# A mixture-of-experts gather by two float32r summands, with the choice matrix stationary

**Profiler page.** One profiled execution on the slowest core, in us unless ns is written; L12 is line 12 of the kernel. 1 busy time (PEld: TensorE's weight loads), 2 busy tenths in 40 slices (PEclk: granted clock), 3 DMA queues, 4 the chain that ended last, 5 costly groups with the idle time before them and its releaser, 6 DMA issues.

```text
span 2697.7 us, 30890 instructions
## 1 busy us (share of the span) xinstructions
PE 2531.7 (94%) x12528; PEld 1351.3 (50%) x12528; DVE 863.9 (32%) x1547; ACT 530.0 (20%) x1050; POOL 250.4 (9%) x193
## 2 busy tenths in 40 slices
PE   7999899997999999978899899989999889999996
PEld 3445446544444445434874586454555445444442
DVE  2234411114332233345543563052102233332233
ACT  1121300212111111133221321083002111111111
POOL 0004200002000000002531352000000110000000
PEclk9999999997999999989999899989999999999998
DMA  5210204203999999930001001002221259999994
GB/s 210 94 63 32 109 0 156 94 31 123 415 396 400 405 405 405 376 125 32 1 32 62 32 1 63 31 1 109 110 77 69 84 233 407 404 394 402 404 405 193
DMA packets 35714, 498.17 MB, mean 185 GB/s; under 512 B 3889, under 2 KB 3889, under 8 KB 5809
## 3 DMA queue, kind: packets, MB, share of 16 engines
q1 hardware_dynamic: 34944, 494.40, 44.8%
q0 software_dynamic: 688, 2.62, 0.3%
HBM read 494.91 MB, written 2.10 MB: 184 GB/s over the span
## 4 chain that ended last, share of the span: by engine, by line
PE 89%; DVE 5%; ACT 3%; POOL 1%; issue 1%; PEldq 0%; DMA 0%; DVEq 0%; PEld 0%; ACTq 0%; POOLq 0%
PE bank L894 16%; PE bank L661 10%; PE bank L913 8%; PE bank L1970 8%; PE bank L850 7%; PE bank L1422 6%; PE bank L2054 4%; PE bank L439 4%; PE bank L1980 3%; PE bank L926 3%; PE bank L927 2%; PE bank L424 2%; PE bank L465 2%; PE bank L1474 2%; PE bank L2147 1%
## 5 line engine op out<-in xcount | busy, mean ns | idle before, releaser
L894 PE MATMUL bank<-weights,arena 128*64 128x512 f32 x2048 | 445.0, 592 | 1.6 <-DVE arena L939 1.6
L894 PEld LDWEIGHTS bank<-weights,arena 128*64 128x64 f32 x2048 | 147.0, 137 | 293.1 <-issue 291.2
L661 PE MATMUL bank<-weights,arena 128*128 128x512 f32 x640 | 277.5, 595 | 3.6 <-DVE arena L1761 1.6
L913 PE MATMUL bank<-weights,arena 128*64 128x512 f32 x1024 | 226.8, 595 | 0.0
L1970 PE MATMUL bank<-arena,weights 128*128 128x512 f32 x512 | 225.5, 596 | 0.8 <-DVE arena L2476 0.8
L850 PE MATMUL bank<-arena 128*128 128x128 bf16 x3072 | 216.0, 222 | 2.6 <-DVEq L1188 2.6
L850 PEld LDWEIGHTS bank<-arena 128*128 128x128 bf16 x3072 | 176.9, 99 | 63.9 <-issue 63.9
L958 DVE TENSOR_TENSOR h<-h,bank 128x512 f32<-128x512 f32 x256 | 174.3, 686 | 102.9 <-PE bank L927 100.2
L661 PEld LDWEIGHTS bank<-weights,arena 128*128 128x128 f32 x640 | 121.9, 191 | 156.8 <-issue 151.0
L1422 PE MATMUL bank<-arena,weights 128*128 128x512 f32 x384 | 167.2, 593 | 1.3 <-DVE arena L337 1.3
L1970 PEld LDWEIGHTS bank<-arena,weights 128*128 128x128 f32 x512 | 96.1, 191 | 114.5 <-issue 113.4
(11 more groups left out here) (369 smaller groups left out, 2879.0 us busy)
## 6 DMA issues: line engine op xcount, KB each, us to landing
weights<-in_moe_w_gate SPq DMA_DIRECT2D x64, 2048.0 KB, 11.4
weights<-in_moe_w_up SPq DMA_DIRECT2D x64, 2048.0 KB, 15.2
weights<-in_moe_w_down SPq DMA_DIRECT2D x64, 2048.0 KB, 10.5
weights<-in_od_w_in SPq DMA_DIRECT2D x11, 2048.0 KB, 8.2
weights<-in_ev_w_in SPq DMA_DIRECT2D x8, 2048.0 KB, 18.0
weights<-in_xa_wk SPq DMA_DIRECT2D x4, 2048.0 KB, 9.1
weights<-in_xa_wq SPq DMA_DIRECT2D x4, 2048.0 KB, 11.6
weights<-in_xa_wv SPq DMA_DIRECT2D x4, 2048.0 KB, 15.3
```

Of the source, the lines that this page charges most:

```text
L661: mm = pe.matmul(bank, t[:, i * P:(i + 1) * P], w[:, c % 4, n * 512:(n + 1) * 512], start=c == 0, stop=c == len(tiles) - 1)
L894: mm = pe.matmul(bank[e * CAP:(e + 1) * CAP, :], self.xsT[:, c, e * CAP:(e + 1) * CAP], wt[:, c, :], start=c == 0, stop=c == KD - 1)
L913: mm = pe.matmul(k.banks[4 + n][e * CAP:(e + 1) * CAP, :], self.hT[:, m, e * CAP:(e + 1) * CAP], wt[:, m, n * 512:(n + 1) * 512], start=m ...
```

**Starting point.**

| what | value |
|---|---|
| median time of 3 runs | 2698.21 us (2697.52 to 2698.45) |
| profiled execution, its own time | 2699.45 us |
| its span | 2697.7 us |
| granted TensorE clock, mean over the span | 0.971 of full |
| TensorE matmul busy | 2531.7 us (94%) |
| VectorE busy | 863.9 us (32%) |
| ScalarE busy | 530.0 us (20%) |
| HBM read | 494.91 MB, 184 GB/s over the span |
| chain that ended last, share of TensorE | 89% |
| of that the gather matmuls (line 850) | 7% |

**Reference program.**

```python
g_sel = argmax(softmax(xf @ w_group + b_group))            # one of 4 groups
top_p, top_i = top_k(softmax(e_logits_of_group), 2)        # two of its 8 experts
gate = g_w * top_p / sum(top_p)
...
xs = x_pad[slot_tok]                                       # gather the tokens of an expert
ys = (silu(xs @ w_gate[e]) * (xs @ w_up[e])) @ w_down[e]   # 1024 -> 512 -> 1024
y = zeros.at[slot_tok].add(ys * slot_w)                    # scatter back, weighted
```

**Modification.** The rows are split into two float32r summands: a rounded part and the rest. They lie in buffers of their own type over the same SBUF. In the gather the choice matrix (now float32r) is the stationary operand, and 512 columns of a summand are the moving one, so that the product has slots on partitions. ScalarE copies the product from PSUM to SBUF, and TensorE transposes it in eight blocks between the two halves of the down matmuls (for the first pair of a layer, right after the gather). VectorE then stores the transposed blocks with the gain as before, and adds all eight scattered tiles ahead of that. The preparation of the summands is one ScalarE copy and one GpSimd subtraction per token tile in place of three and two.

```diff
-        for half in range(2):
-            bank = k.banks[half]
+        for c in range(8):
+            half = c // 4
+            if scattered is not None:
+                self.scatter_one(pe, sg, scattered, c)
+            for j, part in enumerate(self.parts):
+                mm = pe.matmul(k.banks[half], self.S[:, c % 4, :], part[:, c % 4, half * 512:(half + 1) * 512],
+                               start=c % 4 == j == 0, stop=c % 4 == 3 and j == 1)
+            if c % 4 == 3:
+                mm.then_inc(sg.x_full, 1)
+            if c == 1 and hidden is not None:
+                self.turn_hidden(pe, sg, hidden)
+
+    def turn_gathered(self, pe, sg, g):
...
+        for half in range(2):
+            pe.wait_ge(sg.rows_stored, 2 * g + half + 1)
             for a in range(4):
                 c = 4 * half + a
-                if scattered is not None:
-                    self.scatter_one(pe, sg, scattered, c)
-                for i in range(NT):
-                    for j, part in enumerate(self.parts):
-                        mm = pe.matmul(bank[:, a * P:(a + 1) * P], part[:, i, c * P:(c + 1) * P], self.S[:, i, :],
-                                       start=i == j == 0, stop=i == NT - 1 and j == 2)
...
+                mm = pe.transpose(k.banks[half][:, a * P:(a + 1) * P], self.gathered[:, c * P:(c + 1) * P], k.c("ident"))
+            mm.then_inc(sg.xT_full, 1)
...
             mm.then_inc(sg.y_full, 1)
+            if n == 0 and coming is not None:
+                self.turn_gathered(pe, sg, coming)
...
-            dve.wait_ge(sg.x_full, 2 * g + half + 1)
+            dve.wait_ge(sg.xT_full, 2 * g + half + 1)
...
+    def store_rows(self, act, sg, g, half):
+        act.wait_ge(sg.x_full, 2 * g + half + 1)
+        act.activation(self.gathered[:, half * 512:(half + 1) * 512], self.k.banks[half],
+                       ACT.Copy).then_inc(sg.rows_stored, 1)
...
             self.store_hidden(act, sg, g, alone)
+            if not last:
+                self.store_rows(act, sg, g + 1, 0)
             self.store_turned(act, sg, g, alone)
+            if not last:
+                self.store_rows(act, sg, g + 1, 1)
             self.store_down(act, sg, g)
...
-            for half in range(2):
-                if not first:
-                    self.add_scattered(dve, sg, g - 1, range(4 * half, 4 * half + 4))
-                if not last:
-                    self.store_gathered(dve, sg, g + 1, (half,))
+            if not first:
+                self.add_scattered(dve, sg, g - 1)
+            if not last:
+                self.store_gathered(dve, sg, g + 1)
             self.rest_of_down(dve, sg, g)
```

More of the change, by code:

```diff
@@ L227, in __init__ @@
         self.smallbuf = sb("small", small[0].shape[1])
-        with nc.sbuf_tensor("y_parts", [P, 2 * D], F32R) as y, nc.sbuf_tensor("token_of_slot", [P, SEQ], F32R) as t:
-            self.yparts, self.turned = y[:, :], t[:, :]
+        with ExitStack() as shared:
+            word = lambda name, n, dt=F32R: shared.enter_context(nc.sbuf_tensor(name, [P, n], dt))[:, :]
+            self.yparts, self.turned = word("y_parts", 2 * D), word("token_of_slot", SEQ)
+            word("until_x_low", 4096 - 2560, F32)
+            self.xlow = word("x_low", NT * D)
+            word("until_x_high", SPLIT0 - 8192, F32)
+            self.xhigh, self.slot_of_token = word("x_high", NT * D), word("slot_of_token", SEQ)
         self.arena = sb("arena", 20992)
@@ L691, in __init__ @@
         self.x_full = s("x_full")
+        self.rows_stored = s("rows_stored")
+        self.xT_full = s("xT_full")
         self.x_stored = s("x_stored")
@@ L717, in __init__ @@
         self.norm = Norm(k, lambda i: k.h[:, i, :], NT, k.s(f"g_ffn{l}"), self.uT, keep=self.xn)
[L719 to L724, removed]
+        self.parts = [x.rearrange("p (i d) -> p i d", i=NT) for x in (k.xhigh, k.xlow)]
+        self.S = k.slot_of_token.rearrange("p (i s) -> p i s", i=NT)
+        self.gathered = k.at(SPLIT0 + NT * D + SEQ, D)
         self.S2 = k.arena[:, 8704:8960].bitcast(BF16).rearrange("p (i s) -> p i s", i=NT)
@@ L745, in __init__ @@
         self.rexpd, self.rexpd0 = k.reserve("moe_exp_out", 2)
-        self.part, self.part0 = k.reserve("moe_parts", 3 * NT)
-        self.rest, self.rest0 = k.reserve("moe_rests", 2 * NT)
+        self.part, self.part0 = k.reserve("moe_parts", NT)
+        self.rest, self.rest0 = k.reserve("moe_rests", NT)
         self.main = PairSignals(k, "pair")
@@ L841, in gather @@
             self.scatter_ready(pe, sg, scattered)
+        for c in range(8):
[10 more added lines that the diff above has]
+    def turn_gathered(self, pe, sg, g):
+        k = self.k
         for half in range(2):
-            bank = k.banks[half]
+            pe.wait_ge(sg.rows_stored, 2 * g + half + 1)
             for a in range(4):
                 c = 4 * half + a
-                if scattered is not None:
-                    self.scatter_one(pe, sg, scattered, c)
-                for i in range(NT):
-                    for j, part in enumerate(self.parts):
-                        mm = pe.matmul(bank[:, a * P:(a + 1) * P], part[:, i, c * P:(c + 1) * P], self.S[:, i, :],
-                                       start=i == j == 0, stop=i == NT - 1 and j == 2)
[L852 to L855, removed]
+                mm = pe.transpose(k.banks[half][:, a * P:(a + 1) * P], self.gathered[:, c * P:(c + 1) * P], k.c("ident"))
+            mm.then_inc(sg.xT_full, 1)
     def turn(self, pe, sg, g):
@@ L899, in gate_up, with down @@
             mm.then_inc((sg.g_full, sg.u_full)[u], 1)
-    def down(self, pe, sg, g, wait, w, alone=False):
+    def down(self, pe, sg, g, wait, w, alone=False, coming=None):
         k = self.k
@@ L1037, in pe @@
         assert k.W.owed == 0
-        pe.wait_ge(self.part, self.part0 + 3 * NT)
+        pe.wait_ge(self.part, self.part0 + NT)
+        pe.wait_ge(self.rest, self.rest0 + NT)
         self.gather(pe, sg, self.l * PAIRS)
+        self.turn_gathered(pe, sg, self.l * PAIRS)
         def body(pair, g, first, last):
@@ L1050, in body @@
                 self.gather(pe, sg, g + 1, None if first else g - 1, g)
-            self.down(pe, sg, g, wait, w, alone)
+            self.down(pe, sg, g, wait, w, alone, None if last else g + 1)
         self.each(pe, body)
@@ L1062, in again @@
             self.gather(pe, sm, g)
+            self.turn_gathered(pe, sm, g)
             self.gate_up(pe, sm, g, wait, w, alone=True)
@@ L1075, in act @@
         t = self.route_tiles()
[L1077 to L1083, removed]
+        for i in range(NT):
+            act.wait_ge(self.norm.hn, self.norm.hn0 + i + 1)
+            act.activation(self.parts[0][:, i, :], self.xn[:, i, :], ACT.Copy).then_inc(self.part, 1)
         act.wait_ge(self.rexp, self.rexp0 + 1)
@@ L1088, in act @@
         act.activation(t["eexp"], t["ediff"], ACT.Exp).then_inc(self.rexpd, 1)
+        for half in range(2):
+            self.store_rows(act, sg, self.l * PAIRS, half)
         def body(pair, g, first, last):
@@ L1100, in again @@
             sm = self.more
+            for half in range(2):
+                self.store_rows(act, sm, g, half)
             self.silu(act, sm, g, alone=True)
@@ L1251, in pool @@
         k = self.k
[L1252 to L1258, removed]
+        for i in range(NT):
+            pool.wait_ge(self.part, self.part0 + i + 1)
+            pool.wait_ge(k.R.full, self.r0 + 2 * i + 2)
+            pool.tensor_tensor(self.parts[1][:, i, :], self.xn[:, i, :], self.parts[0][:, i, :],
+                               ALU.subtract).then_inc(self.rest, 1)
 class Store:
```

**Outcome.** Run time went down by 1.3%.

The changed kernel takes 2662.61 us (median of 4 runs, 2661.86 to 2663.11), the kernel before, timed beside it, 2698.33 us; the ratio is 0.9868 with a 95% interval from 0.9851 to 0.9885. The span of the profiled execution falls from 2697.7 to 2661.2 us.

A forecast was written before the change was run, and what follows sets the result against it. TensorE was taken as the bound, with the weight stream as limit. 5.5 - 3.7 - 0.9 + 0.45 gave about 1.4 us less per pair, 42 to 50 us over two layers of fifteen gathers: 2653 us, 8 in 10 between 2640 and 2670.

The forecast's parts named there:

- old gather removed: Gather, per pair: eight groups of twelve bf16 matmuls of 128 columns at 0.69 us go, 5.5 us in all.
- float32r gather added: Gather, per pair: sixteen float32r matmuls of 512 columns, priced by the scatter's second matmul at 0.23 us, cost about 3.7 us.
- eight transposes: Gathered rows, per pair: eight fp32 transposes cost 0.88 us, as four take 0.44 us.
- down matmuls broken in two: Down matmuls, per pair: two halves of 3.5 us each, with no extra cost entered in the sum.
- scatter matmuls, no bf16 ahead of them: First scatter matmul after each gather group falls from 0.29 to about 0.23 us; eight times, 0.45 us back per pair.
- TensorE sets the pair: MoE pairs: TensorE is busy the whole 31.30 us, so time off its queue counts directly until the weight stream needs it.
- ScalarE's copies and VectorE's reordered stores: Two extra copies of 0.6 us and the stores run under the down matmul halves, 3.5 us each; no new wait.
- the feared pace of 0.43 us: Strongest way to lose: float32r gather takes 6.9 us, some 2 us more per pair, ending near 2760 us; slower 0.04.
- The possible 1.8 us per pair: Saving per pair perhaps 1.8 us instead of about 1.4, if the long run of equal matmuls streams tighter.
- a possible floor at 30.3 us per pair: Weight stream: 0.97 of 31.3 us is 30.3 us of DMA per pair, above the roughly 29.8 us TensorE would need.
- a hard floor: Weight stream as strict limit on the pairs: only some 30 us gained instead of about 42 to 50 us.
- the first gather of a layer: Start of each MoE layer: this gather stands alone with its copy exposed, and roughly breaks even or gains a little.

**Why the prediction was right in its direction and too large in its sum.**

Foreseen were 2653 us, measured 2662.6: 35.7 us less than before in place of 45. The main cause of the outcome: per pair of experts the gather puts 8192 columns through TensorE in place of 12288, and does so in matmuls of 512 float32r columns, at which float32r is as fast per column as bf16. Its matmuls fell from 5.52 to 3.65 us per pair. With three bf16 summands in the new order the kernel took 2719.6 us; with the two float32r summands in the old order, at 128 moving columns, 2753.0 us; with both, 2662.6 us, against 2696.1 to 2698.3 us before. The gain needs both.

Point by point, per pair:

| term | foreseen, us | measured, us |
|---|---|---|
| old gather removed | -5.5 | -5.52 (8 x 0.69) |
| float32r gather added | +3.7 | +3.65 |
| eight transposes | +0.9 | +1.02 |
| down matmuls broken in two | 0 | +0.14 (2 x 3.58 against 7.02) |
| scatter matmuls, no bf16 ahead of them | -0.45 | -0.36 (3.78 against 4.14) |
| sum | -1.35 | -1.07; by the starts of the gate matmuls -1.05 |

- That TensorE sets the pair, so that time taken from its queue counts in full, held. With half of the down weights left unloaded, and the DMA share at 0.86 in place of 1.00, a pair took the same 30.2 us. That ScalarE's copies and VectorE's reordered stores would bring no new wait held too: over the 16 pairs of layer 0 TensorE's matmuls left 1.07 us idle, before and after.
- The price of a float32r matmul, taken from the scatter's second matmul at 0.23 us, was right, and the feared pace of 0.43 us didn't come. The price per column would not have carried over to 128 moving columns: there a matmul took 0.105 us, nearly twice as much per column. What holds it there isn't shown; that each matmul loads its own stationary block is likely, as f32 matmuls of 64 columns with a block each took 0.108 us.
- The step that was mis-sized is that of the transposes. I took eight of them at the price of four others that stand among full-width matmuls (0.44 us), and took the down matmuls around them as free of charge. Between the two halves of the down matmuls, whose stationary blocks are 64 columns wide, they take 1.02 us, and the down matmuls 0.14 us more; with the transposes moved ahead of all the down matmuls these went back to 7.02 us, and with half of the down weights left unloaded nothing changed in either. That is 0.28 us per pair less gain, 8 us over two layers, and with it most of what the sum was too large by in the pairs: 42 us were foreseen there (30 gathers at 1.4) and 30.1 measured. That the change of width is what costs is argued and not shown.
- The scatter matmuls gave back 0.36 us and not 0.45: only six of the eight that come first in their group got faster, by 0.06 us each. The first of a pair still follows bf16 work and stays at 0.34 us, and the one behind the hidden rows' transposes was at 0.23 us before.
- The possible 1.8 us per pair in place of 1.4, from a tighter stream of equal matmuls, didn't come: they take 0.23 us as before.
- The weight stream was read as a possible floor at 30.3 us per pair, from a DMA share of 0.97 at 31.3 us. That floor was too high. With the low summand's matmuls left out a pair went down to 29.37 us and no further, with TensorE waiting for weights and the stream at 428 GB/s. The pair of the changed kernel, at 30.21 us, lies 0.84 us above it. The prediction also said that a hard floor would leave some 30 us of gain, and the pairs gained 30.1: that is chance, as the pair kept its length when the stream was lightened.
- That the first gather of a layer breaks even or gains a little was about right: from its start to the first gate matmul 7.71 us became 7.60 in layer 1, at a mean granted clock of 0.81 of full before and 0.78 after. In layer 0, 9.13 us became 7.58, but there the clock was 0.67 before and 0.78 after. The 16 routing matmuls ahead of it went from 6.09 to 5.27 us in the same way, at 0.59 and 0.69. So some 2 us of layer 0's gain stand beside a higher granted clock and not beside less work, and the sum of the prediction had nothing of the kind: that the time came as near as it did is partly luck.
- Not foreseen: the stretch ahead of a layer's first gather gains too, for the preparation of the summands no longer runs on GpSimd while VectorE routes. The bias add of layer 0's routing took 1.92 us before and 0.33 after; it ended at 640.05 us, as GpSimd's row of subtractions (from 629.41 us, 10.46 us long) ended at 639.87. The Trainium skill says in SBUF — State Buffer, "Who interferes with whom", that a VectorE instruction with two SBUF inputs contends with a GpSimd instruction that reads SBUF, and that the one which comes second is blocked until the first is done; these traces agree.
- The last 1.5 us lie behind the last layer, where the chain of before has 3.68 us of TensorE's sequencer at a branch and that of after has none; behind layer 0 both have it, with 3.35 and 3.81 us. Behind the last layer it is also there with the two float32r summands in the old order (3.47 us) and with three bf16 summands in the new one (3.38 us), and missing in the other three variants of the changed kernel. So it seems to go with the kernel rather than with the execution; its cause is open.

**What to carry to other kernels.**

Price a gather or any matmul by a row of the same type and the same length, with its stationary load: here float32r cost the same per moving column as bf16 at 512 columns, and nearly twice that at 128 with a new stationary block each time. Eight full-width transposes put between matmuls with 64 stationary columns cost 0.14 us more than two groups of four elsewhere, and the matmuls around them another 0.14. When DMA share reaches 1.00, lighten the stream, and separately lighten the engine, before calling either the bound: here the stream still had 3% to give, and a whole microsecond more saved on TensorE would meet it.

**What the runs showed of the hardware that I had not expected.**

A matmul that follows others of its kind and loads a stationary block of its own takes in float32r 0.228 us for 512 moving columns and 0.105 us for 128; in bf16 0.22 us for 512 (0.66 / 3) and 0.057 us for 128 (0.69 / 12). The granted clock was 1.00 in all four stretches. The Trainium skill, in TensorE: Matmul & The Clock Gate, "Back-to-back issue gap", gives N / 2.4 + 2.5 ns for an isolated matmul of N columns at the full clock, 216 ns for 512 and 56 ns for 128, without the time to load the stationary operand. The bf16 rows are close to both and the float32r row at 512 columns is within 6%; at 128 columns of float32r the measurement is nearly double, and decides. For a stream of loads and matmuls the same section has 81 ns for 128 columns and 131 ns for 512; the bf16 rows, at 57 and 220 ns, agree with neither.

The weight stream ran at 417 GB/s with a DMA share of 1.00 in the changed kernel, and at 428 GB/s with 1.01 where the low summand's matmuls were left out and TensorE freed the slots sooner. The Trainium skill puts the ceiling of the SBUF ports at 435.2 GB/s (DMA: Bandwidth & Descriptors, "Where 436 GB/s comes from"); the 428 GB/s are 98% of it and do not exceed it, though no run here shows where the ceiling lies. The limit of about 358 GB/s per core that the same section names was exceeded here, by a kernel that runs on one core of the chip.
